# An encoder block on one core: buffers for the fold inputs, order of the first loads, the gate bias, and the order of TensorE in mixing

**Profile.** The page is one execution under the profiler, slowest core; times in us unless marked ns, Lnnn a source line. Parts: engine busy times, 40 slices in busy tenths (PEclk is TensorE's granted clock), DMA queues, the critical chain, the costliest instruction groups (busy, mean ns, idle before and its releaser), DMA issues.

```text
span 3157.8 us, 24718 instructions
## 1 busy us (share of the span) xinstructions
PE 2905.1 (92%) x7592; PEld 1368.9 (43%) x7592; DVE 2249.0 (71%) x4394; ACT 545.5 (17%) x1465; POOL 1354.2 (43%) x1083
## 2 busy tenths in 40 slices
PE   6886989889899897999999999989999999999997
PEld 4553544444444443444444444434444444434443
DVE  0001134978879658898888888878878878878888
ACT  2222222221221221111111111111111111211112
POOL 1010002677777765034454444534544434444543
PEclk9887999898998999999999999999999999999998
DMA  7778658576675677579999999999999999999997
GB/s 287 297 259 298 201 177 282 163 217 198 188 245 168 198 213 242 215 286 398 396 406 412 396 415 402 395 403 363 385 406 391 400 397 360 391 400 373 405 404 283
DMA packets 361699, 1003.71 MB, mean 318 GB/s; under 512 B 36888, under 2 KB 209560, under 8 KB 292960
## 3 DMA queue, kind: packets, MB, share of 16 engines
q0 software_dynamic: 94496, 555.81, 43.7%
q1 hardware_dynamic: 250560, 412.77, 38.1%
q10 hardware_dynamic: 16512, 33.55, 2.7%
HBM read 937.02 MB, written 65.01 MB: 317 GB/s over the span
## 4 chain that ended last, share of the span: by engine, by line
PE 59%; DMA 15%; DVE 11%; SPq 2%; issue 2%; ACT 2%; DVEq 0%; ACTq 0%
PE bank L943 26%; DMA region<-in_peer_u_t 14%; PE bank L930 13%; PE bank L922 7%; PE bank L909 4%; PE bank L890 3%; PE bank L872 1%; PE bank L825 1%; PE bank L807 1%; PE bank L920 1%; DVE region L1225 1%; SPq L681 1%; DVE nmax L1147 1%; DVE region L1339 1%; DVE region L1336 1%
## 5 line engine op out<-in xcount | busy, mean ns | idle before, releaser
L790 POOL DMA_INDIRECT region<-in_peer_uv,chosen x512 | 816.1, 1594 | 1061.6 <-DVE region L1393 864.0
L930 PE MATMUL bank<-region 128*128 128x512 f32 x2048 | 907.4, 602 | 59.8 <-DMA region<-in_peer_u_t 53.7
L943 PE MATMUL bank<-region 128*128 128x512 f32 x2048 | 884.1, 592 | 0.0
L775 POOL DMA_INDIRECT expert_gate_scratch<-region x512 | 508.2, 992 | 484.9 <-DVE region L1344 275.8
L1393 DVE SCALAR_TENSOR_TENSOR region<-region,coef 128x1024 f32<-128x1024 f32 x512 | 655.7, 1281 | 9.2
L930 PEld LDWEIGHTS bank<-region 128*128 128x128 f32 x2048 | 392.4, 193 | 569.7 <-issue 553.7
L1378 DVE CUSTOM_DVE_ANT_0 region<-region 128x1024 f32<-128x1024 f32 x512 | 606.7, 1218 | 30.3 <-DMA region<-in_peer_uv,chosen 30.0
L943 PEld LDWEIGHTS bank<-region 128*128 128x128 f32 x2048 | 389.1, 190 | 489.8 <-issue 488.4
L909 PE MATMUL bank<-region 128*128 128x512 f32 x512 | 235.4, 615 | 44.5 <-ACT region L1025 42.3
L1055 ACT ACTIVATE gelu<-dots 128x2 f32<-128x2 f32 x256 | 52.1, 204 | 1173.6 <-DVE dots L1378 1173.5
L1410 DVE TENSOR_TENSOR region<-region 128x512 f32<-128x512 f32 x128 | 88.3, 690 | 210.9 <-ACT region L1063 210.8
(11 more groups left out here) (140 smaller groups left out, 1849.7 us busy)
## 6 DMA issues: line engine op xcount, KB each, us to landing
region<-in_w_gate SPq DMA_DIRECT2D x64, 1024.0 KB
region<-key_weight_scratch SPq DMA_DIRECT2D x64, 1024.0 KB
region<-in_peer_uv SPq DMA_DIRECT2D x128, 512.0 KB, 17.8
region<-in_peer_u_t SPq DMA_DIRECT2D x128, 512.0 KB, 21.1
expert_gate_scratch<-region ACTq DMA_DIRECT2D x8, 4096.0 KB, 21.3
region<-in_w_out SPq DMA_DIRECT2D x32, 1024.0 KB
region<-expert_gate_scratch SPq DMA_DIRECT2D x128, 256.0 KB, 23.7
region<-in_bias_table SPq DMA_DIRECT2D x8, 1538.0 KB, 8.7
```

The lines of the kernel that those rows point to most:

```text
L775: pool.indirect_dma_start(gates_of, bass.IndirectOffsetOnAxis(cell[:, r % CELLS, at:at + 1], 0), cell_gate[:, r % CELLS, at:at + 1], None) ...
L790: pool.indirect_dma_start(rows_uv[:, n % RING, :], None, peer_uv[:, :], bass.IndirectOffsetOnAxis(chosen[:, n:n + 1], 0)).then_inc(rows_in ...
L930: last = nc.tensor.matmul(bank[:, 0:DT], u_rows[c % NU][:, k, :], h2T_dense[:, k, :], start=(k == 0), stop=(k == KC - 1))
L943: last = nc.tensor.matmul(bank[:, :], a_rows[c % NA][:, t * P:(t + 1) * P], v_rows[c % NV][:, half * BANK:(half + 1) * BANK], start=(q == ...
```

**Starting point.**

| what | before |
|---|---|
| time, median of 3 | 3170.26 us (3145.49 to 3171.2) |
| profiled execution, its own time | 3159.64 us |
| its span | 3157.8 us |
| mean granted TensorE clock | 0.959 |
| TensorE busy (PE) | 2905.1 us, 92% |
| VectorE busy (DVE) | 2249.0 us, 71% |
| GpSimd busy (POOL) | 1354.2 us, 43% |
| ScalarE busy (ACT) | 545.5 us, 17% |
| bytes moved | 1003.71 MB, mean 318 GB/s |

**Computes.**

```python
h = _rmsnorm(x, norm1_g[l])
q, k, v, u = split(h @ w_in[l])                    # 1024 -> 512, 128, 128, 512
o_attn = _windowed_gqa(q, k, v, sink_logits[l])    # 128-token bands, 8 heads
o_pool = _pool_mixer(u, pool_w[l], pool_scale[l])
gates = sigmoid(h @ w_gate[l] + b_gate[l])         # 1024 -> 2 x 1024
merged = gates[:, :, 0] * (o_attn @ w_branch[l, 0]) + gates[:, :, 1] * (o_pool @ w_branch[l, 1])
x = x + merged @ w_out[l]
h2 = _rmsnorm(x, norm2_g[l])
# PEER: scores of 8 heads x 2 x 128 keys, two top-16 searches and one over the 256 sums,
# then 16 of 16384 single-neuron experts for each head: gelu(u_e . h2) * gate * v_e
x = x + _peer(h2, w_query[l], sub_keys[l], u_table[l], v_table[l])
return _rmsnorm(x, norm_final_g)
```

**Modification.** It has five parts.

- Projection: the inputs of the fold (`wqT_sb`, `skT_sb`) have two buffers, and the first load of them follows the first part of `w_in`. For tile 0 the fold stands behind the q projection.
- Start of the second block: the constants (`band`, `pool_w`, `pool_scale`) and h are loaded ahead of the three streamed weight buffers.
- Gates: the matrix multiplication that added the bias is gone. VectorE adds the bias when it empties the bank, four times a tile; ScalarE takes the sigmoid of all 2048 columns at once, an iteration later. The gates' banks are now those of the ring `b_dve`, which VectorE empties, with the branches and the output; before, they were in the ring `turns`, emptied by ScalarE. `merged` lies in the gates' buffer.
- Mixing: TensorE turns h2 ahead of attention and turns `merged` ahead of a gate; gates run in the order 2, 3, 0, 1.
- Experts: SyncE issues the loads of a group's `u` rows and gate rows first and the `v` rows behind them, where before the three went row by row.

```diff
@@ projection @@
                     def load_fold(t):
-                        if t:
-                            fold.filled(sp, t - 1, 3)
+                        if t > 1:
+                            fold.filled(sp, t - 2, 3)
...
@@ TensorE, gates @@
-                    if c == 0:
+                    if c == 2:
                         pe.wait_ge(hT_in, 16 * t + 16)
-                        if t == 0:
-                            pe.wait_ge(gate_bias_in, 32)
                     weights = streamed("gate", t, c)
-                    bank = turns.claim(pe, 0, turn_at["gate", t, c])
-                    nc.tensor.matmul(bank[:, :], pick[0:4, c, :], gate_bias[0:4, :], start=True, stop=False)
+                    bank = b_dve.claim(pe, 0, bank_at["gate", t, c])
                     for k in range(KC):
                         last = nc.tensor.matmul(bank[:, :], hT_now[:, k, :], weights[:, k, :],
-                                                start=False, stop=(k == KC - 1))
-                    last.then_inc(turns.full, 1)
+                                                start=(k == 0), stop=(k == KC - 1))
+                    last.then_inc(b_dve.full, 1)
@@ TensorE, the loop @@
                 for i in range(TILES + 2):
                     now, before, routed = i < TILES, 1 <= i <= TILES, i >= 2
+                    if routed:
+                        turn_h2(i - 2)
                     if now:
                         attend(i)
                     if routed:
-                        turn_h2(i - 2)
                         score(i - 2, 0)
                     if before:
                         branch(i - 1)
                     if routed:
                         score(i - 2, 1)
                     if now:
-                        gate(i, 0)
+                        gate(i, 2)
                         weigh(i)
-                        gate(i, 1)
+                        gate(i, 3)
                     if routed:
                         score(i - 2, 2)
+                    if before:
+                        turn_merged(i - 1)
                     if now:
-                        gate(i, 2)
+                        gate(i, 0)
                     if before:
                         output(i - 1)
                     if routed:
                         score(i - 2, 3)
                     if now:
-                        gate(i, 3)
+                        gate(i, 1)
                         finish(i)
@@ ScalarE @@
-                def gate(t, c):
-                    bank = turns.filled(act, 0, turn_at["gate", t, c])
-                    if c == 0:
-                        after(act, merged_ready, 2 * t)
-                    nc.scalar.activation(gates[:, c * BANK:(c + 1) * BANK], bank[:, :], ACT.Sigmoid
-                                         ).then_inc(turns.free, 1)
+                def open_gates(t):
+                    act.wait_ge(b_dve.free, 2 + bank_at["gate", t, 1] + 1)
+                    nc.scalar.activation(gates, gates, ACT.Sigmoid).then_inc(gates_ready, 1)
@@ VectorE @@
+                def gate(t, c):
+                    if t == 0 and c == 2:
+                        dve.wait_ge(gate_bias_in, 16)
+                    if c >= 2:
+                        after(dve, merged_ready, 2 * t)
+                    bank = b_dve.filled(dve, 0, bank_at["gate", t, c])
+                    part = slice(c * BANK, (c + 1) * BANK)
+                    nc.vector.tensor_tensor(gates[:, part], bank[:, :], gate_bias[:, part], ALU.add
+                                            ).then_inc(b_dve.free, 1)
@@ SyncE, experts @@
-                for c in range(NU, N_KEYS):
-                    load_u(c)
-                    load_gate_rows(c)
-                    if c >= NV:
-                        load_v(c)
+                for g in range(GROUPS_OF):
+                    for c in range(PER * g, PER * g + PER):
+                        if c + NU < N_KEYS:
+                            load_u(c + NU)
+                            load_gate_rows(c + NU)
+                    for c in range(PER * g + NV, PER * g + NV + PER):
+                        if c < N_KEYS:
+                            load_v(c)
```

More of the change, by code:

```diff
@@ L227, in encoder_block @@
             zeros = take(PW)
-            wqT_sb = take(2 * D).rearrange("p (s n) -> p s n", s=2)
-            skT_sb = take(2 * N_KEYS).rearrange("p (s n) -> p s n", s=2)
+            wqT_sb = [take(2 * D).rearrange("p (s n) -> p s n", s=2) for _ in range(2)]
+            skT_sb = [take(2 * N_KEYS).rearrange("p (s n) -> p s n", s=2) for _ in range(2)]
             x_in = sem("x_in")
@@ L235, in encoder_block @@
             fold = Ring(psum[4:8], sem("fold_full"), sem("fold_free"), 4)
-            fold_in, wp_out_stored = sem("fold_in"), sem("wp_out_stored")
+            fold_in, wp_out_stored = [sem(f"fold_in{i}") for i in range(2)], sem("wp_out_stored")
             v_ready = sem("v_ready")
@@ L247, in load_fold @@
                     def load_fold(t):
-                        if t:
-                            fold.filled(sp, t - 1, 3)
[L250 to L253, removed]
+                        if t > 1:
+                            fold.filled(sp, t - 2, 3)
+                        sp.dma_start(wqT_sb[t % 2], w_query_t[rows(t), :].rearrange("p (s n) -> p s n", s=2)
+                                     ).then_inc(fold_in[t % 2], 16)
+                        sp.dma_start(skT_sb[t % 2], sub_keys_t[rows(t), :].rearrange("p (s n) -> p s n", s=2)
+                                     ).then_inc(fold_in[t % 2], 16)
                     sp.dma_start(xin[:, :], x[0:P, :]).then_inc(x_in, 16)
@@ L261, in _ @@
                                      ).then_inc(win_in[part], 16)
+                        if part == 0:
+                            load_fold(0)
                     for t in range(1, TILES):
@@ L343, in _ @@
                         clear(t)
-                        for c in range(2):
-                            fold_out(t, c)
+                        if t:
+                            for c in range(2):
+                                fold_out(t, c)
                         bank = by_act.filled(act, t, Q)
@@ L349, in _ @@
                                              ACT.Copy).then_inc(by_act.free, 1)
+                        if t == 0:
+                            for c in range(2):
+                                fold_out(t, c)
                         bank = by_act.filled(act, t, KV)
@@ L395, in fold_keys @@
                         if c == 0:
-                            pe.wait_ge(fold_in, 32 * t + 32)
+                            pe.wait_ge(fold_in[t % 2], 32 * (t // 2) + 32)
                         bank = fold.claim(pe, t, c)
@@ L401, in fold_keys @@
                                 last = nc.tensor.matmul(bank[:, (2 * k + s) * P:(2 * k + s + 1) * P],
-                                                        wqT_sb[:, s, at:at + P], skT_sb[:, s, :],
+                                                        wqT_sb[t % 2][:, s, at:at + P],
+                                                        skT_sb[t % 2][:, s, :],
                                                         start=True, stop=True)
@@ L414, in _ @@
                             last.then_inc(by_act.full, 1)
-                        for c in range(2):
-                            fold_keys(t, c)
+                        if t:
+                            for c in range(2):
+                                fold_keys(t, c)
                         by_act.emptied(pe, t, HT + 1)
                         project(t, by_act, Q, 0)
+                        if t == 0:
+                            for c in range(2):
+                                fold_keys(t, c)
                         project(t, by_act, KV, 1)
@@ L460, in encoder_block @@
         hit_by_key = hit.rearrange("p (n a) -> p n a", a=CK)
-        merged = take(D)
         hT_now = take(D).rearrange("p (k n) -> p k n", k=KC)
-        pick = take(4 * P).rearrange("p (c n) -> p c n", c=4)
-        gate_bias = take(BANK)
+        gate_bias = take(2 * D)
         cell = take(CELLS * CK, U32).rearrange("p (r n) -> p r n", r=CELLS)
@@ L472, in encoder_block @@
         h2 = xres
+        merged = gates[:, 0:D]
         mT = take(D).rearrange("p (k n) -> p k n", k=KC)
@@ L478, in encoder_block @@
         GROUPS_OF = N_KEYS // PER
-        stream_order, turn_order = [], []
+        stream_order, turn_order, bank_order = [], [], []
         for i in range(TILES + 2):
[L481 to L485, removed]
+            for kind, t, c in (("h2T", i - 2, 0), ("h2T", i - 2, 1), ("key", i - 2, 0),
+                               ("branch", i - 1, 0), ("branch", i - 1, 1), ("branch", i - 1, 2), ("branch", i - 1, 3),
+                               ("key", i - 2, 1), ("gate", i, 2), ("gate", i, 3), ("key", i - 2, 2),
+                               ("mT", i - 1, 0), ("mT", i - 1, 1), ("gate", i, 0), ("out", i - 1, 0), ("out", i - 1, 1),
```

(70 more changed lines are left out.)

18 lines of the change are left out of this document (7 added, 11 removed).

**After the run.** Run time went down by 5.3%.

The changed kernel takes 2993.43 us (median of 4, 2991.84 to 2996.13) against 3161.3 us for the kernel before (median of 4, 3145.49 to 3171.2). The ratio is 0.9474, 95% interval 0.9426 to 0.9522: 168 us less. The 3170.26 us given above for the kernel before is the median of three of these four launches. The profiled execution's own time is 2994.65 us, its span 2992.7 us.

What follows compares the result with a forecast made beforehand. TensorE was taken to bound all three stages, busy 92% of the span. Projection 25, second block's start 12, loop 60 and experts 30 sum to 127 us off 3170: 3043, stated as 3045 us, range 2985 to 3105.

Steps and rivals of the forecast that it cites:

- the four places of the gain: Projection 25 us, start of the second block 12 us, loop 60 us, experts 30 us: TensorE's lost time expected back.
- The experts, forecast 30 us: Experts: new load order removes TensorE's 53.7 us waits for u rows; 30 us counted, DMA engines being at share 1.00.
- the stretch that the forecast read: Experts, 1500 to 2000 us in the kernel before: DMA engines at share 1.00 and 403 GB/s.
- Projection, forecast 25 us: Projection: TensorE waits 29.1 us for the fold's inputs; two buffers give a load a whole tile to land, 25 us gained.
- The start of the second block, forecast 12 us: Second block's start: TensorE's 17.0 us wait for pooling constants, now loaded first; 12 us gained.
- The allowance for a later first gate weight: Second block's start: first gate weights come later because constants go first, so 12 us counted of 17.0 us.
- The loop, forecast 60 of 79 us: Loop: bias multiplications 36.3 us, waits for h2 about 32 and for merged 11 make 79 us of TensorE's; 60 come through.
- forecast to fall by 11 us: Loop, output: TensorE waits 25.1 us for merged turned; seven tiles lose their wait, about 11 us.
- the allowance of 19 us: Loop: VectorE, busy 86.6 of 100 us, takes 32 additions (22 us) and empties gate banks, so only 60 of 79 count.
- The way to slower: Loop: TensorE claims 32 gate banks only when VectorE reaches them, 6 us each, 192 us against 127; 3235 us, slower 0.02.

**Why the prediction was right or wrong.**

The forecast was 3045 us, within 2985 to 3105, from 3170 us; measured were 2993.4 us against 3161.3. The direction and the four places of the gain were right, and the sizes were not. In the traces the experts gave 66.9 us where 30 were forecast, projection 42.1 where 25 were, the start of the second block 17.8 where 12 were, and the loop 38.3 where 60 were. That the total lies within the range, close to its lower end, is in part luck: three terms came out 59.8 us too small in all and one 21.7 us too large. Had the loop given its 60 us, the kernel would have come to about 2972 us.

**The experts, forecast 30 us, measured 66.9: the main cause of the gain, and the term most wrongly sized.** In the kernel before, the load of a v row that waits for a whole group stood in SyncE's list ahead of the next u rows, so that TensorE waited 53.7 us for them. The forecast saw this. It then took about half, because the DMA engines were at share 1.00 and 403 GB/s from 1500 to 2000 us. That step failed. With the u rows of a group loaded ahead of the v rows, and nothing else of the change, the kernel before fell from 3159.5 to 3094.7 us; with the old row by row order alone put back the changed kernel rose from 2993.4 to 3064.9 us. The DMA engines moved 412 GB/s from 1500 to 2000 us once the loads were grouped: their share of 1.00 did not say that TensorE's loads were short of rate. And the stretch that the forecast read was the best of the stage. From 2000 to 3000 us TensorE stood 43 us and the DMA engines moved only 388 to 392 GB/s at share 0.98. The wait was not the whole price either: behind some of the waits TensorE's granted clock was down (0.50 in the 3.5 us behind one of 7.7 us), and its u multiplications took 907.4 us against 890.3 in the changed kernel. 49.7 us less of waits and 17.1 us of faster multiplications make the gain.

**Projection, forecast 25 us, measured 42.1.** The wait of 29.1 us for the fold's inputs went as said. What was left out is again the clock: the fold's multiplications took 45.2 us behind the waits and 31.2 us without them. With the late loads put back alone in the changed kernel projection took 46.3 us longer and the kernel 48 us. The sum should have held 29 + 14.

**The start of the second block, forecast 12 us, measured 17.8.** The wait of 17.0 us for the constants went. The allowance for a later first gate weight was not needed: TensorE was idle 0.39 us before the first gate. No run took this part alone.

**The loop, forecast 60 of 79 us, measured 38.3.** The 79 us were bias multiplications, which went (39.7 us over the span), and 43 us of waits for h2 and merged turned. The waits are the step that failed: TensorE's idle time in the loop did not fall but grew, from 88 to 102 us, while its busy time fell from 907 to 855 us. The waits for h2 turned (the scores' input) fell from 42.3 to 3.4 us, more than forecast. But those ahead of the output, forecast to fall by 11 us, grew from 25.1 to 42.0 us, and 31.6 us of waits for the branches' banks came in. VectorE was the right suspect, busy 86.6 of 100 us before, but the allowance of 19 us for it was too small: taking 93 us of routing work from VectorE in the changed kernel shortened the loop by 75.6 us, with TensorE's work unchanged. Relieving TensorE in the kernel before, without bias and with h2 turned early and VectorE's list untouched, brought the same 31.6 us of new waits for VectorE, and a loop 50 to 60 us shorter, against 38.3 us in the change.

**The way to slower came in part, and at another place.** The forecast's worst case was TensorE waiting for each of the 32 gate banks until VectorE came to it in its list, 6 us each, 192 us in all. Ahead of the gates TensorE waited 0.4 us. But the output now takes its banks from the same ring. In four tiles its multiplications waited 27.9 us in all, and each time they started 0.10 us after VectorE had emptied the bank of a gate, 4.2 us after merged was turned. With the gates' banks left to ScalarE, no bias, h2 turned early and the loads grouped, the output waited 29.3 us in all against 42.0 in the change, and the loop took 944.4 us against 956.6. The 12.7 us more of waits there match the 12.2 us. It is likely that the shared ring, with the 32 additions on VectorE (21.9 us), costs this, but no run changed it by itself.

The Trainium skill, page "Trainium Kernel Development and Optimization", section "Best Practices", advises to double-buffer so that DMA and compute overlap. For the fold's inputs this case agrees, with 48 us. For the u rows buffers were not what was short: they had five all along, and TensorE waited 53.7 us, since the load that should have filled a free buffer stood behind another in one list.

**What to carry to other kernels.**

Look where the engine that issues loads is itself waiting: a load whose buffer comes free late should not stand ahead of one whose buffer is free and needed sooner. Here that order alone was worth 65 us, at a DMA share that looked full. Read such a share from the stretches where the time is lost, not from the best one. Price a wait of TensorE with what follows it: 4.05 us of wait took 6.5 us. Where a second engine is busy 87% of a stage, time taken from the first may come through only in part, and work on the second is dear: 93 us taken off it gave 76 us. When banks move into a ring that another engine empties, look at every user of that ring: here the gates did not wait, and the output behind them did.

**What the runs showed of the hardware.**

A DMA share of 1.00 left room: the experts' stretch from 1500 to 2000 us moved 403 GB/s at share 1.00 in the kernel before and 413 GB/s at 1.01 in the changed one. Over the whole stage, from the first to the last multiplication, it was 382 GB/s at 0.96 and then 396 at 0.98. VectorE's waits for gathered rows grew from 30.0 to 152.9 us as TensorE's stopped, and the time fell all the same: TensorE was busy 500 of 500 us and set the pace. After a wait of 7.7 us TensorE's granted clock was 0.50 in the next 3.5 us; after waits near 4 us the next 16 fold records took 3.79 us instead of 1.95, and some of the loss reached into the group behind them. After waits of 2.67 and 2.78 us for u rows the next 16 records took 7.10 us, next to no loss.
